# A hybrid encoder layer with a mixture of experts: eight bins of finished tokens instead of seven, a tail of four tiles per turn, and index columns loaded at the beginning of the experts

**Profiler page.** The page is one execution under the profiler, slowest core; times in us unless marked ns, Lnnn a source line. Parts: engine busy times, 40 slices in busy tenths (PEclk is TensorE's granted clock), DMA queues, the critical chain, the costliest instruction groups (busy, mean ns, idle before and its releaser), DMA issues. The chain is left out here.

```text
span 2412.6 us, 48509 instructions
## 1 busy us (share of the span) xinstructions
PE 2140.6 (89%) x13933; PEld 1868.1 (77%) x13934; DVE 1477.4 (61%) x2704; ACT 1292.0 (54%) x2476; POOL 773.7 (32%) x759
## 2 busy tenths in 40 slices
PE   5999999999999984999999933999989999999880
PEld 5999999999999973888888832878867777877770
DVE  6665556656655564766777743666656756666641
ACT  4655566556565662555555522655655655556541
POOL 2000000000000002333344423666655656665563
PEclk8999999999999996999999965999999999999995
DMA  7111111111111117334444317687899899889962
GB/s 171 36 35 35 35 49 47 35 43 35 35 35 35 43 36 208 140 140 147 148 149 147 139 53 218 164 231 206 215 286 272 227 282 255 206 227 295 255 149 78
DMA packets 265456, 334.05 MB, mean 138 GB/s; under 512 B 83762, under 2 KB 210738, under 8 KB 265331
## 3 DMA queue, kind: packets, MB, share of 16 engines
q1 hardware_dynamic: 209874, 219.84, 28.2%
q0 software_dynamic: 55472, 113.21, 19.3%
HBM read 262.76 MB, written 147.21 MB: 170 GB/s over the span
## 5 line engine op out<-in xcount | busy, mean ns | idle before, releaser
L110 PE MATMUL proj<-u_hi,w_lo 128*128 128x256 f32 x1792 | 524.1, 292 | 29.4 <-DVE u_lo L550 12.3
L111 PE MATMUL proj<-u_lo,w_hi 128*128 128x256 f32 x1792 | 508.2, 284 | 0.0
L112 PE MATMUL proj<-u_hi,w_hi 128*128 128x256 f32 x1792 | 508.1, 284 | 0.0
L110 PEld LDWEIGHTS proj<-u_hi,w_lo 128*128 128x128 f32 x1792 | 344.5, 192 | 47.1 <-issue 39.7
L111 PEld LDWEIGHTS proj<-u_lo,w_hi 128*128 128x128 f32 x1792 | 344.8, 192 | 1.2
L112 PEld LDWEIGHTS proj<-u_hi,w_hi 128*128 128x128 f32 x1792 | 344.6, 192 | 0.0
L840 POOL MEMSET unused<- 128x660 int32 x1 | 0.6, 647 | 900.8 <-POOLq L118 900.8
L110 PE MATMUL gu<-gu_hi,x_lo 128*128 (+1 forms) x680 | 275.5, 405 | 6.9 <-DVE gu_lo L1739 6.9
L112 PE MATMUL gu<-gu_hi,x_hi 128*128 (+1 forms) x680 | 268.5, 395 | 0.0
L111 PE MATMUL gu<-gu_lo,x_hi 128*128 (+1 forms) x680 | 266.6, 392 | 0.0
L1739 DVE TENSOR_TENSOR gu_lo<-gu_raw,gu_hi (+1 forms) x128 | 151.0, 1221 | 64.3 <-ACT gu_hi L1671 62.8
(11 more groups left out here) (334 smaller groups left out, 5017.0 us busy)
## 6 DMA issues: line engine op xcount, KB each, us to landing
gu_raw<-in_w_gate SPq DMA_DIRECT2D x32, 1024.0 KB
gu_raw<-in_w_up SPq DMA_DIRECT2D x32, 1024.0 KB
dn_raw<-in_w_down SPq DMA_DIRECT2D x32, 1024.0 KB
xt<-in_x SPq DMA_DIRECT2D x34, 512.0 KB, 4.7
mt<-mixT SPq DMA_DIRECT2D x34, 512.0 KB, 4.3
x_tile<-in_x SPq DMA_DIRECT2D x34, 512.0 KB, 5.0
h_rows<-h_tile SPq DMA_DIRECT2D x32, 512.0 KB, 4.1
u_rows<-u_tile SPq DMA_DIRECT2D x32, 512.0 KB, 2.7
```

The source lines that it names most:

```text
L110: pe.matmul(out, w_lo, x_hi, start=first, stop=False)
L111: pe.matmul(out, w_hi, x_lo, start=False, stop=False)
L112: return pe.matmul(out, w_hi, x_hi, start=False, stop=last)
```

**Timings so far.**

- median of three runs: 2421.29 us (2419.74 to 2424.88)
- profiled execution: 2414.39 us, span 2412.6 us
- mean granted TensorE clock: 0.954
- PE busy: 2140.6 us, 89% of the span
- VectorE / ScalarE / GpSimd busy: 1477.4 / 1292.0 / 773.7 us
- store of a finished tile in the loop, L1521: 85 issues
- gathers of the tail, L1583: 8 issues

**Computes.**

```python
g_w, g_idx = lax.top_k(softmax(xf @ w_group_router), 1)
e_w, e_idx = lax.top_k(softmax(e_sel), TOP_K)          # TOP_K = 2, 8 experts per group
...                                                    # sort tokens by expert, blocks of 128
hid = jax.nn.silu(xblk @ w_gate[e]) * (xblk @ w_up[e])
y = (hid @ w_down[e]) * row_w
h = h + zeros_like(xt).at[row_tok].add(y)
out = rms_norm(h, final_g)
```

**Modification.** An eighth bin is added: the fourth group is divided up to 27, 28, 29, 30 or 31. The tail takes four tiles per turn instead of eight, so it has up to ten turns instead of five. SyncE loads the index columns of the first turn before the loop of steps; in each turn it then waits until the turn's stores have landed and loads the columns of the next turn. GpSimd reads the number of turns before its last wait. The fill of the lists is made in three pieces instead of four, because the lists grew from 40 to 41.

```diff
-BINS_END = (7, 15, 23, 28, 29, 30, 31)
+BINS_END = (7, 15, 23, 27, 28, 29, 30, 31)
...
-        FILLS = 4
+        FILLS = 3
...
-TAIL_SHIFT = 3
+TAIL_SHIFT = 2
 TAIL_U = 1 << TAIL_SHIFT
...
             def load_tile(at, dst, landed):
-                start = sp.value_load(tiles[0:1, bass.ds(at, 1)], min_val=0, max_val=NS * LIST - P)
+                at = slice(at, at + 1) if isinstance(at, int) else bass.ds(at, 1)
+                start = sp.value_load(tiles[0:1, at], min_val=0, max_val=NS * LIST - P)
...
             load_weights(planned(sp, 1, NTH, E - 1), 1)
+            for b in range(TAIL_U):
+                load_tile(NBLK + b, tidx[b][:], tidx_in)
             n_iter = iterations(sp)
...
             with sp.Fori(0, NTI) as t:
                 with sp.If(t < n_tail):
-                    t_stored.wait(sp, t, 0)
+                    t_stored.wait(sp, t, TAIL_U)
                     sp.sem_inc(begun, 1)
+                    nxt = sp.snap((t + 1) % NTI)
                     for b in range(TAIL_U):
-                        load_tile(t * TAIL_U + (NBLK + b), tidx[b][:], tidx_in)
+                        load_tile(nxt * TAIL_U + (NBLK + b), tidx[b][:], tidx_in)
                     sp.sem_inc(begun, 1)
...
+            sp.wait_ge(tidx_in.sem, n_tail * (16 * TAIL_U) + 16 * TAIL_U)
+            sp.sem_inc(begun, 1)
             sp.wait_ge(t_stored.sem, n_tail * (16 * TAIL_U) + 16)
...
             add_y(U - 1)
+            n_tail = tail_turns(pool)
             pool.wait_ge(y_added.sem, n_iter * (16 * U) + 48)
             pool.sem_inc(begun, 1)
-            n_tail = tail_turns(pool)
```

**Outcome.** Change in run time: -0.92%.

The changed kernel takes 2399.15 us, the median of four runs (2396.48 to 2404.18), against 2421.75 us before (2419.74 to 2424.88): a ratio of 0.9908 with a 95% interval of 0.9888 to 0.9928, or 22.6 us less. The profiled execution took 2398.29 us, its span is 2396.5 us.

A forecast was written before the change was run, and what follows sets the result against it. Between loop and tail the bound was SyncE's late arrival, not data. An end near 2387 (25.5 us less than 2412.6), against 1.4 us planning and about 1 us loop traffic, gave net 23 us less: 2398 us, range 2388 to 2413.

The forecast's parts named there:

- The tail waits for SyncE's index columns: Between loop and tail: with four columns loaded early, GpSimd waits only for its last addition, about 2353, some 23 us earlier.
- One turn of four tiles is enough: Tail: six tiles held rows; splitting the fourth bin moves two into the loop, leaving four for a single turn.
- strongest rival: Tail: five tiles remain; a second turn waits about 7 us, costs another 25 us; about 2425 us; chance of slower 0.12.
- The turn shrinks to 12.7 us for the first store and 21 us in all: Tail turn: fewer gathers and squares, half the stores; first store from 17.7 to 12.7 us, last from 32.5 to 21.
- The loads that no turn uses (the spare loads) and the skipped turns delay the end by about 9 us: After the last stores: four unused column loads, about 4.3 us plus 2 us landing, then nine empty turns; end near 2387.
- Planning costs 1.4 us: Planning: four more dependent VectorE operations, each about 0.35 us, so 1.4 us against the gain.
- The loop costs 1 us more: Step loop: two more tiles of traffic cost about 1 us.
- SyncE's late arrival at the tail: Between loop and tail: the limit, not data; SyncE begins loading index columns at 2363.88, taking 8.5 us for eight.
- the longer list adds nothing visible: Lists: their greater length was said to add no visible time.

**Why the predicted time was right, and what in its reasons was not.**

The change took 22.6 us off (2421.75 to 2399.15 us), and the main cause is a shorter tail: from the last addition of expert outputs to the end the profile shows 41.9 us against 65.8 us, 23.9 us less. The first gather of finished rows comes 20.6 us sooner, the turn itself is 13.1 us shorter (20.3 against 33.4 us from the first gather to the last store), and 9.9 us are given back behind the last store. The prediction was 23 us less, and most of its steps hold:

- *The tail waits for SyncE's index columns; with them loaded ahead of the loop (the early load) the first gather starts 23 us sooner.* Counted from the last addition it starts 20.6 us sooner: 8.4 against 29.0 us, where the prediction put about 6. With the early load alone, seven bins and eight tiles per turn, it was 8.4 us as well.
- *One turn of four tiles is enough, because the eighth bin moves two tiles into the loop.* The tail has four gathers, and 382 rows where 566 were. With seven bins but four tiles per turn and the early load there were two turns, 70.7 us of tail and 2420.36 us. That is the outcome that the prediction named as its strongest rival, at a price of 21 us against the changed kernel, where 27 us had been put on it.
- *The turn shrinks to 12.7 us for the first store and 21 us in all.* 12.1 and 20.3 us.
- *The loads that no turn uses (the spare loads) and the skipped turns delay the end by about 9 us.* From the first spare load to the end the profile shows 9.8 us.
- *Planning costs 1.4 us.* 1.4 us.
- *The loop costs 1 us more.* Its profile shows 7.5 us more. The added tiles explain at most a part of it: in the kernels whose SyncE does not fetch its loop again (below), the loop took 880.5 to 885.6 us with them and 880.8 us without. The profiled execution of before was also among the quickest of its runs, and the whole difference of the two profiles is 16.1 us, not 22.6.

**The step that failed** is the one in which the prediction takes SyncE's late arrival at the tail, 24.9 us after its last load in the loop, as given, to be removed only by loading ahead. That the tail waited for SyncE was right; why SyncE was late was not asked. Beside it stands the sentence that the longer list adds nothing visible: the list's fill in three pieces instead of four, nothing else changed, takes 33.4 us off. The lateness is the cost of fetching SyncE's own program. In the kernel before, instruction packets come back in every iteration: five of 8192 bytes each time, 60 in twelve iterations. After the last active iteration the same happens: SyncE still jumps back to the loop's start and over its body for two iterations past the needed number, and around these jumps stand six pieces of 2.0 to 5.9 us with no wait that the profile shows. The chain of waits of the kernel before has them one after another (L1442 is the loop's own line):

```profile
2338.95 0.34 SPq L1424
...
2339.86 5.87 issue
...
2345.87 3.52 issue
2349.43 3.98 issue
2353.41 0.05 SPq L1442
2353.47 2.96 issue
...
2356.56 2.82 issue
2359.42 2.03 issue
...
2363.88 0.35 SPq L1424
```

Between 2339.3 and 2363 us the instruction queue brings 11 packets; on the same way with the fill in three pieces it brings one.

```profile
q14 instruction: 11, 0.09, 1.3%
```

The place of the loop decides it. In SyncE's compiled program, counted with the labels of its branches, the loop is 377 positions long. Where it starts at position 279 (the kernel before with its lists filled in three pieces instead of four, and nothing else changed) no packet comes from 1600 to 2330 us, SyncE reaches the tail in 4.7 us, and the kernel takes 2389.14 us instead of 2422.53. Where it starts at 280, as before, or at 303, as after the change, it brings five packets per iteration. The eighth bin with the fill in three pieces starts it at 279 and took 2392.32 us; the same kernel with one semaphore increment more took 2424.18 us. So one instruction is worth 32 us: 17.8 us between last addition and end (66.1 against 48.3 us) and 13.6 us in the loop (899.1 against 885.5 us).

The Trainium skill, Advanced Engine Details and Errata, section ISA Cache, has lines of 256 instructions (16KB) and only two of them for each engine but TensorE. The Trainium skill, Runtime: NRT & Kernel Launch, section Instruction fetch mechanics, adds that "A taken branch whose target isn't in the current 2-page window forces a DMA fetch of the target page". By these, a loop of 377 instructions fits if it touches two lines and is fetched again if it touches three. All six places tried can be divided so: 279 and 406 without fetches, 280, 303, 304 and 328 with them. They can be divided as well by units of one 8192-byte packet, half of such a line, if the loop fits when it touches three and not when it touches four, and five packets per iteration are no whole number of 16 KB lines. So the size of the unit stays open, and so does where it begins; the runs show that the limit lies between 279 and 280.

What this does to the change: its early loads put 24 positions ahead of SyncE's loop, where the fill in three pieces had just brought it to the good side of the limit. The changed kernel with its loop moved by a block that is never run took 2385.16 us, 14.0 us less than the change as it stands, nearly all of it in the loop (880.5 against 895.5 us), since the early load hides SyncE's way to the tail. And with all of the change but the early load the kernel took 2376.25 us: there SyncE is at the tail in 5.0 us, the first gather comes 9.1 us after the last addition, and nothing is loaded in vain. The early load then saves 0.7 us before the turn and costs 7.9 us after it (13.3 against 5.4 us from last store to end). It gains only against a SyncE that is late for another reason. Without the fetches the eighth bin and the smaller turn are worth 11 to 13 us: 2376.25 against 2389.14 us, with the kernel before at 2420.81 and 2422.53 us beside them.

That the number came out is in part luck. Nothing in its reasons fixed the place of SyncE's loop; the forecast met the measured time because both kernels pay for the fetches, and the change hides the part that lay ahead of the tail. With its loop at a good place the same change takes 37 us off the kernel before (2385.16 against 2422.53 us), where 23 were predicted.

How the 7 to 15 us in the loop come about is only partly shown. The changed kernel issues its weight loads ever later than its moved copy, with some ups and downs: the third still 0.3 us sooner, the fourteenth 8.0 us and the last 14.1 us later, and the products with the down weights wait longer. The waits of TensorE between 1500 and 2345 us, for the changed kernel and then for its moved copy (waited for: us in total, times, longest us):

```profile
PE yp L110 <- issue: 21.3, 5, 11.4
```

```profile
PE yp L110 <- issue: 11.0, 5, 6.0
```

This does not hold for every pair, though: the kernel before, with the fetches, has 13.0 us of these waits, and with the fill in three pieces, without them, it has 16.0 us and a loop 7.3 us shorter. In the loop TensorE's granted clock stood at the lower of its two levels for 24 us in the changed kernel against 7 us in its moved copy, but for 10 us before against 14 us with the fill in three pieces. So which wait carries the fetches into the loop's time is not shown. The loop also varies from one execution to the next: before, all runs span 12.8 us.

**What to carry to other kernels.**

Before a late engine is worked around, look at what makes it late. Long pieces of "issue" on a sequencer, together with packets of the instruction queue that return in every iteration, meant here that it waited for its own program, and a shift of the loop by one instruction cured that at the cause. A shorter body, or no iterations past the needed number, might do it too; neither was tried. A change that adds or removes even one instruction ahead of a long loop can move the time by more than what it was made for (33.4 against 22.6 us here), so a part is only priced when the packet count of the two kernels is the same. Loading ahead for a turn that may not exist puts its landing on the path to the end (7.9 us here); a guard by the number of turns was not tried.

**What the runs showed that was not expected.**

- One semaphore increment of SyncE ahead of the loop, in the kernel with the eighth bin alone: 2424.18 us against 2392.32 us, and 95 instruction packets against 20.
- With eight tiles per turn and no early load, from last addition to end: 65.8 and 66.1 us where SyncE's loop is fetched again, 48.4 and 48.3 us where it is not. With the early load and four tiles the fetches make no such difference: 41.9 us with them, 42.9 us without.
- The loop itself took 888.0 to 899.1 us in the five kernels with fetches and 880.5 to 885.6 us in the four without, one profile each.
- A turn that is skipped is not free: with one turn of ten needed the end came 5.4 us after the last store, with one of five 3.4 us, so about 0.4 us for each.
